# Expert products of a mixture of experts as three TensorE passes over weights split in two

**Trace summary.** The page is one execution under the profiler, slowest core; times in us unless marked ns, Lnnn a source line. Parts: engine busy times, 40 slices in busy tenths (PEclk is TensorE's granted clock), DMA queues, the critical chain, the costliest instruction groups (busy, mean ns, idle before and its releaser), DMA issues. The chain is left out here.

```text
span 5150.0 us, 46174 instructions
## 1 busy us (share of the span) xinstructions
PE 3952.3 (77%) x17990; PEld 2953.9 (57%) x17990; DVE 2391.2 (46%) x3864; ACT 1280.9 (25%) x2112; POOL 789.5 (15%) x500
## 2 busy tenths in 40 slices
PE   5869877484999885786747999697678699955578
PEld 3557766362555484675534555376566598834456
DVE  5542299535000035998552000252684205568844
ACT  2111111310000112665310000242553222222222
POOL 2302122010000001000000000021111332233311
PEclk6879988797999987999878999798888899977789
DMA  3232222344888521001365888421003422134341
GB/s 98 74 107 90 106 86 70 118 185 187 302 297 305 178 95 61 7 10 32 107 237 209 313 302 298 136 64 54 15 20 118 137 94 86 70 114 135 105 165 58
DMA packets 341712, 675.18 MB, mean 131 GB/s; under 512 B 57591, under 2 KB 191223, under 8 KB 336312
## 3 DMA queue, kind: packets, MB, share of 16 engines
q1 hardware_dynamic: 312168, 563.42, 31.5%
q0 software_dynamic: 29328, 108.81, 6.3%
HBM read 549.61 MB, written 122.55 MB: 131 GB/s over the span
## 5 line engine op out<-in xcount | busy, mean ns | idle before, releaser
L1483 PE MATMUL ps<-w,xT 128*128 128x384 f32 x2048 | 670.6, 489 | 3.2 <-DVE xT L1448 1.7
L1483 PEld LDWEIGHTS ps<-w,xT 128*128 128x128 f32 x2048 | 391.7, 191 | 282.3 <-issue 17.5
L1629 DVE TENSOR_TENSOR hid<-hid,ps 128x768 f32<-128x768 f32 x32 | 30.5, 955 | 968.7 <-PE ps L1483 968.7
L185 PE MATMUL ps<-uT_hi,w_hi 128*128 128x512 f32 (+1 forms) x976 | 387.3, 397 | 24.2 <-POOL w_lo L370 18.1
L186 PE MATMUL ps<-uT_lo,w_hi 128*128 128x512 f32 (+1 forms) x976 | 384.9, 394 | 0.0
L187 PE MATMUL ps<-uT_hi,w_lo 128*128 128x512 f32 (+1 forms) x976 | 384.9, 394 | 0.0
L1497 PE MATMUL ps<-w,hidT 128*128 128x512 f32 x768 | 338.1, 597 | 21.5 <-DVE hidT L1448 20.6
L185 PE MATMUL ps<-w_hi,y_hi 128*128 128x512 f32 x640 | 253.9, 397 | 84.1 <-DVE w_lo L370 84.1
L185 PE MATMUL ps<-w_hi,uT_hi 128*128 128x256 f32 x992 | 280.1, 282 | 24.8 <-POOL w_lo L370 18.1
L187 PE MATMUL ps<-w_hi,uT_lo 128*128 128x256 f32 x992 | 280.2, 282 | 0.0
L186 PE MATMUL ps<-w_lo,uT_hi 128*128 128x256 f32 x992 | 279.5, 282 | 0.0
(11 more groups left out here) (430 smaller groups left out, 7990.5 us busy)
## 6 DMA issues: line engine op xcount, KB each, us to landing
w<-in_exp_w_gate SPq DMA_DIRECT2D x64, 1536.0 KB, 10.5
w<-in_exp_w_up SPq DMA_DIRECT2D x64, 1536.0 KB, 9.8
w<-in_exp_w_down SPq DMA_DIRECT2D x64, 1536.0 KB, 10.4
w_raw<-in_ssd_w_in SPq DMA_DIRECT2D x21, 1024.0 KB, 5.9
rows<-csD SPq DMA_DIRECT2D x8, 2048.0 KB, 14.3
KD<-kst POOLq DMA_DIRECT2D x12, 1024.0 KB, 4.5
K<-KD SPq DMA_DIRECT2D x12, 1024.0 KB, 4.8
y_raw<-yD SPq DMA_DIRECT2D x24, 512.0 KB, 8.9
```

The lines of the kernel that those rows point to most:

```text
L185: e.matmul(out, a.hi, b.hi, start=start, stop=False)
L1483: m = e.matmul(ps[:, 2 + 2 * w + hf, 0:384], xT[x % 2][:, k, :], piece(name, x, k // 4)[:, k % 4, hf * 384:hf * 384 + 384], start=k == 0, ...
L1629: e.tensor_tensor(hv, hv, ps[:, 4:6, 0:384], ALU.mult).then_inc(*h_ready.inc())
```

**Starting point.**

| what | value |
|---|---|
| time, median of 3 runs | 5143.15 us (5139.75 to 5146.65) |
| profiled execution, its own time | 5151.77 us |
| its span | 5150.0 us |
| PE (TensorE matmul) busy | 3952.3 us (77%) |
| DVE (VectorE) busy | 2391.2 us (46%) |
| ACT (ScalarE) busy | 1280.9 us (25%) |
| POOL (GpSimd) busy | 789.5 us (15%) |
| DMA, three slices within the first expert loop | 302, 297 and 305 GB/s, 8 tenths of the DMA engines busy |

**Task.**

```python
def expert_choice_ffn(xn, w_router, w_gate, w_up, w_down):
    ...
    aff = jax.nn.softmax((xn @ w_router).astype(jnp.float32), axis=-1)
    g, idx = lax.top_k(jnp.swapaxes(aff, 1, 2), cap)
    bidx = jnp.arange(B)[:, None, None]
    xg = xn[bidx, idx]
    hid = jax.nn.silu(jnp.einsum('becd,edf->becf', xg, w_gate)) * jnp.einsum('becd,edf->becf', xg, w_up)
    y = jnp.einsum('becf,efd->becd', hid, w_down) * g[..., None].astype(xn.dtype)
    return jnp.zeros_like(xn).at[bidx, idx].add(y)
```

**Patch.**

```diff
-    NW = 11
+    NRAW, NSPLIT = 5, 4
...
-    wr = P.ring("w", NW, [128, 3072])
-    xT = P.ring("xT", 2, [128, 8, 128])
+    xr = P.ring("xr", 2, [128, 8, 128])
...
-    hid, hidT = P.ring("hid", 2, [128, 768]), P.ring("hidT", 2, [128, 6, 128])
-    x_in, c_in, w_in = P.dsems("x_in", 8), P.dsem("c_in"), P.dsems("w_piece", NW)
+    hid, hidT = P.sb("hid", [128, 768]), P.pair("hidT", [128, 6, 128])
+    xT = [P.pair("xT", [128, 8, 128]) for _ in range(2)]
+    raw = P.ring("w_raw", NRAW, [128, 2048])
+    wsp = [P.pair("w", [128, 2048]) for _ in range(NSPLIT)]
+    x_in, c_in, w_in = P.dsems("x_in", 8), P.dsem("c_in"), P.dsems("w_piece", NRAW)
...
+    for x in range(17):
+        if x < 16:
+            order += [(w, x, i) for w in "gu" for i in range(4)]
+        if x:
+            order += [("d", x - 1, i) for i in range(3)]
...
+    NP = len(order)
+    pooled = [n for n in range(NP) if n < NSPLIT or order[n][0] == "d"]
+    others = [n for n in range(NP) if n not in pooled]
...
-                e.wait_ge(*piece_used(*order[n - NW][0:2]))
-            e.dma_start(piece(w, x, i), src[:, i * k:(i + 1) * k, :]).then_inc(*w_in[n % NW].dma())
...
+                wait_lo(e, n - NRAW)
+            e.dma_start(blocks(raw[n % NRAW], n), src[:, 2 * i:2 * i + 2, :]).then_inc(*w_in[n % NRAW].dma())
...
+    def wait_lo(e, n):
+        e.wait_ge(*(w_lo0.at(pooled.index(n) + 1) if n in pooled else w_lo.at(others.index(n) + 1)))
+    def split_hi(e, n):
+        if n < NP:
+            e.wait_ge(*w_in[n % NRAW].landed(n // NRAW + 1))
+            if n >= NSPLIT:
+                e.wait_ge(*w_used.at(n - NSPLIT + 1))
+            w = width(n)
+            e.activation(wsp[n % NSPLIT].hi[:, 0:w], raw[n % NRAW][:, 0:w], ACT.Copy).then_inc(*w_hi.inc())
+    def split_lo(e, n, done):
+        if n < NP:
+            w, o = width(n), wsp[n % NSPLIT]
+            e.wait_ge(*w_hi.at(n + 1))
+            e.tensor_tensor(o.lo[:, 0:w], raw[n % NRAW][:, 0:w], o.hi[:, 0:w].bitcast(F32), ALU.subtract
+                            ).then_inc(*done.inc())
...
-    def up(e, x):
-        wait_turned(e, ("x", x))
-        e.wait_ge(*(h_ready.at(x) if x else gat_v.at(1)))
-        for w, name in enumerate("gu"):
...
+    def used(w, x):
+        return w_used.at(place[w, x, 2 if w == "d" else 3] + 1)
...
+    def hidden_mm(e, x):
+        e.wait_ge(*h_ready.at(x + 1))
+        e.wait_ge(*(xt_lo.at(2 * x + 4) if x < 15 else ht_lo.at(30)))
+        for b in range(2):
+            for j in range(3):
+                k = 3 * b + j
+                m = e.transpose(ps[:, b, j * 128:(j + 1) * 128], hid[:, k * 128:(k + 1) * 128], ident[:])
+            m.then_inc(*ht_mm.inc())
+    def product(e, n, left, k0, out, cols, first, last):
+        wait_lo(e, n)
+        w = wsp[n % NSPLIT]
+        for k in range(2):
             for hf in range(2):
-                for k in range(8):
-                    if hf == 0 and k % 4 == 0:
-                        landed(e, name, x, k // 4)
-                    m = e.matmul(ps[:, 2 + 2 * w + hf, 0:384], xT[x % 2][:, k, :],
-                                 piece(name, x, k // 4)[:, k % 4, hf * 384:hf * 384 + 384], start=k == 0, stop=k == 7)
-                m.then_inc(*up_mm.inc())
+                at = (2 * k + hf) * cols
+                m = mm3(e, out[:, hf, 0:cols], left[:, k0 + k, :], w[:, at:at + cols], first and k == 0, last and k == 1)
+        m.then_inc(*w_used.inc())
+    def up(e, x, w):
+        if w == "g":
+            e.wait_ge(*xt_lo.at(2 * x + 2))
+            e.wait_ge(*(h_silu.at(x) if x else gat_v.at(1)))
+        elif x:
+            e.wait_ge(*h_ready.at(x))
+        b = 2 if w == "g" else 4
+        for i in range(4):
+            product(e, place[w, x, i], xT[x % 2], 2 * i, ps[:, b:b + 2, :], 384, i == 0, i == 3)
     def down(e, x):
-        e.wait_ge(*h_ready.at(x + 1))
-        turn(e, ("h", x), hid[x % 2], 6)
-        wait_turned(e, ("h", x))
+        e.wait_ge(*ht_lo.at(2 * x + 2))
         if x:
             e.wait_ge(*y_ready.at(x))
-        for hf in range(2):
-            for k in range(6):
-                if hf == 0 and k % 3 == 0:
-                    landed(e, "d", x, k // 3)
-                m = e.matmul(ps[:, 6 + hf, :], hidT[x % 2][:, k, :], piece("d", x, k // 3)[:, k % 3, hf * 512:hf * 512 + 512],
-                             start=k == 0, stop=k == 5)
-            m.then_inc(*dn_mm.inc())
-    def turn_x(e, x):
-        e.wait_ge(*gx_in[x % 4].landed(x // 4 + 1))
-        turn(e, ("x", x), big[x % 4], 8)
+        for i in range(3):
+            product(e, place["d", x, i], hidT, 2 * i, ps[:, 6:8, :], 512, i == 0, i == 2)
...
         for x in range(16):
-            up(e, x)
+            up(e, x, "g")
+            if x:
+                hidden_mm(e, x - 1)
+            up(e, x, "u")
             if x + 1 < 16:
-                turn_x(e, x + 1)
+                tokens_mm(e, x + 1)
             if x:
                 down(e, x - 1)
+        hidden_mm(e, 15)
         down(e, 15)
...
+    def hidden_hi(e, x):
+        if x:
+            e.wait_ge(*used("d", x - 1))
+        for b in range(2):
+            e.wait_ge(*ht_mm.at(2 * x + b + 1))
+            e.activation(hidT.hi[:, 3 * b:3 * b + 3, :], blocks_of(b, 3), ACT.Copy).then_inc(*ht_hi.inc())
...
+    def silu(e, x):
+        e.wait_ge(*used("g", x))
+        if x:
+            e.wait_ge(*ht_mm.at(2 * x))
+        e.activation(hid[:].rearrange("p (a n) -> p a n", a=2), ps[:, 2:4, 0:384], ACT.Silu).then_inc(*h_silu.inc())
...
+        for n in range(NSPLIT):
+            split_hi(e, n)
+        tokens_hi(e, 0)
...
         for x in range(16):
-            e.wait_ge(*up_mm.at(4 * x + 2))
+            for i in range(4):
+                n = place["g", x, i]
+                if n >= NSPLIT:
+                    split_hi(e, n)
+                if x and i == 0:
+                    tokens_hi(e, x)
             if x >= 2:
-                e.wait_ge(*tr_mm.at(2 * turn_of["h", x - 2] + 2))
-            hv = hid[x % 2][:].rearrange("p (a n) -> p a n", a=2)
-            e.activation(hv, ps[:, 2:4, 0:384], ACT.Silu).then_inc(*h_silu.inc())
-            if x + 1 < 16:
-                if x >= 1:
-                    e.wait_ge(*up_mm.at(4 * x))
-                turned_a(e, ("x", x + 1), xT[(x + 1) % 2], 8)
+                rows_out(e, x - 2)
+            for i in range(4):
+                split_hi(e, place["u", x, i])
             if x:
-                rows(e, x - 1)
-        rows(e, 15)
...
-        turned_v(e, ("x", 0), xT[0])
+        tokens_lo(e, 0)
         for x in range(16):
-            hv = hid[x % 2][:].rearrange("p (a n) -> p a n", a=2)
-            e.wait_ge(*h_silu.at(x + 1))
-            e.wait_ge(*up_mm.at(4 * x + 4))
-            e.tensor_tensor(hv, hv, ps[:, 4:6, 0:384], ALU.mult).then_inc(*h_ready.inc())
-            if x + 1 < 16:
-                turned_v(e, ("x", x + 1), xT[(x + 1) % 2])
+            for i in range(4):
+                n = place["g", x, i]
+                if n >= NSPLIT:
+                    split_lo(e, n, w_lo)
+                if x and i == 0:
+                    gated(e, x - 1)
+                    tokens_lo(e, x)
+            for i in range(4):
+                split_lo(e, place["u", x, i], w_lo)
             if x:
-                if x >= 3:
-                    e.wait_ge(*dn_mm.at(2 * x - 4))
-                turned_v(e, ("h", x - 1), hidT[(x - 1) % 2])
-        e.wait_ge(*dn_mm.at(28))
-        turned_v(e, ("h", 15), hidT[1])
+                hidden_lo(e, x - 1)
+        gated(e, 15)
+        hidden_lo(e, 15)
...
+        for n in range(NSPLIT):
+            split_lo(e, n, w_lo0)
...
             if x + 2 < 16:
                 gather(e, x + 2)
             if x:
-                scatter(e, x - 1)
+                for i in range(3):
+                    split_lo(e, place["d", x - 1, i], w_lo0)
+                if x >= 2:
+                    scatter(e, x - 2)
+        for i in range(3):
+            split_lo(e, place["d", 15, i], w_lo0)
+        scatter(e, 14)
         scatter(e, 15)
```

More of the change, by code:

```diff
@@ L1383, in phase_moe @@
     xn_out, gx_in, sc_out = P.dsem("xn_out", "gdma"), P.dsems("gx_in", 4, "gdma"), P.dsem("sc_out", "gdma")
     x_rms, x_scaled = P.sem("x_rms"), P.sem("x_scaled")
-    tr_mm, tr_v, tr_a = P.sem("tr_mm"), P.sem("tr_v"), P.sem("tr_a")
-    lg_mm, lt_v, lt_a, lg_t = P.sem("lg_mm"), P.sem("lt_v"), P.sem("lt_a"), P.sem("lg_t")
+    r_mm, r_v, r_a = P.sem("r_mm"), P.sem("r_v"), P.sem("r_a")
+    lg_mm, lt_v, lt_a, lg_t, lg_s = P.sem("lg_mm"), P.sem("lt_v"), P.sem("lt_a"), P.sem("lg_t"), P.sem("lg_s")
@@ L1387, in phase_moe @@
     s_exp, s_aff, af_t, af_v = P.sem("s_exp"), P.sem("s_aff"), P.sem("af_t"), P.sem("af_v")
     top, tk_t, tok_v, gat_v = P.sem("top"), P.sem("tk_t"), P.sem("tok_v"), P.sem("gat_v")
-    up_mm, dn_mm = P.sem("up_mm"), P.sem("dn_mm")
-    h_silu, h_ready, y_ready = P.sem("h_silu"), P.sem("h_ready"), P.sem("y_ready")
```

(177 more changed lines are left out.)

**Effect.** Run time stayed within half a per cent, up by 0.18%.

The changed kernel takes 5153.72 us (median, 5143.33 to 5163.38) against 5143.3 us before: ratio 1.0018, 95% interval 1.0009 to 1.0026, about 10 us more in 5143. Of a gain from the cheaper products nothing is left. The profiled execution has a span of 5156.3 us.

What follows compares the result with a forecast made beforehand. The prediction took a 33 us path per expert through ScalarE, GpSimd's three remainders and TensorE's products as the bound, no gain: 5143 + 30 (loads) + 10 (routing) - 8 (first experts) = 5175, taken down to 5165 us, range 5065 to 5250.

Steps and rivals of the forecast that it cites:

- The path through GpSimd: Expert loops: ScalarE's first down piece 1.9 us, three GpSimd remainders 14.0 us, one VectorE piece between them 1.7 us; 17.6 us in all.
- the prediction's way to the other side: Expert loops: VectorE and GpSimd overlap better than in the earlier trace, kernel about 5060 us; faster was given 0.31.
- its path of 30.4 us: Expert loops: length of one expert's path if VectorE and GpSimd overlap better, for a kernel of about 5060 us.
- The expert before: Expert loops before the change: TensorE bounds an expert, 31.5 us of products and about 2 us of transposes and waits, some 33.3 us.
- The path after: Changed expert loops: 17.6 us to the remainders, then down, gate and up products, transposes and handoffs; 33 us, no gain.
- The loads, 30 us: Weight loads in the expert loops: five raw buffers bunch them on a busy DMA, 1 us per expert, 30 us.
- The routing, 10 us: Routing in each phase: GpSimd's first four remainders may hold it up, some 5 us per phase, 10 us in the sum.
- The 4 us that the first expert of a phase was to save: First expert of each phase: saves 4 us per phase, 8 us taken off in the sum.

**Why the prediction was nearly right on the path and too high in the sum.**

- **The main cause.** The three passes did make an expert's products cheaper: with half of the weight loads left out and no remainder on GpSimd in the loop, an expert takes 26.4 us, all of it TensorE's own work, where it took 34.5 us before the change. In the changed kernel it takes 34.8 us, because GpSimd writes the three remainders of a down matrix one after the other in 15.1 us; in the expert looked at, TensorE stood idle for 2.0, 1.5 and 3.0 us, each time until one of them was written. With these remainders moved to VectorE and nothing else changed, the kernel took 5004.2 us, 0.9719 of the time before, where the change as it is takes 1.0018. That is about 150 us. Against the kernel before, the waits for GpSimd, with the late loads that follow from them, ate the whole gain, and the change came out 10 us slower.

- **The path through GpSimd, as predicted.** The prediction put ScalarE's first piece of down and GpSimd's three remainders, with one VectorE piece between them, at 17.6 us; measured from 1511.69 to 1528.83 us, they are 17.1. It had seen in the trace of before that a VectorE instruction stands still while GpSimd works on SBUF. In the changed kernel VectorE's gate remainder takes 4.37 us instead of 1.76, GpSimd's third 6.08 instead of 4.6. The Trainium skill, "SBUF — State Buffer", section "Who interferes with whom", states that a VectorE instruction with two SBUF inputs contends with a GpSimd instruction that reads SBUF, and that the port pair they share is an exclusive lock; the trace agrees, with both numbers. With VectorE made to wait for GpSimd's third remainder, GpSimd's three took 13.6 us, and the kernel 5141.6 us (0.9984 of before against 1.0018, 0.34% less). So the prediction's way to the other side, about 5060 us if the two engines overlapped better, was not reached without the turn either; its path of 30.4 us has no working, since its own terms without the VectorE piece make about 31.3. That run also put off the gate remainders, and with them the up loads, so it doesn't say how much of the rest is GpSimd's own length.

- **The expert before, mis-sized.** The prediction added 31.5 us of products and about 2 us of transposes and waits to 33.3 us (the two make 33.5). From one scatter to the next it is 34.5 us: in that time (1364.0 to 1398.5 us) TensorE was busy for 32.9 us and idle for 1.6, so the transposes and waits were 3.0 us, not 2. Over 32 experts the 1.2 us are 38 us. Against the true 34.5 us a path of 33 us, which the prediction called no gain, would have gained 1.5 us in each expert.

- **The path after, short by the clock.** The prediction took 2.8 us for the last down product, the rate at the full clock. After three waits the clock was granted at 0.50, and the product ran from 1528.89 to 1534.18 us, 5.3 us. By itself this costs nothing, though, since another wait stands behind it: idle products in the waits held the clock at 1.00, and the kernel took 5157.9 us, not less, with ScalarE's waits for up loads grown from 28.4 to 51.4 us in 400. With the loads halved they gave about 19 us; there the idle products themselves kept TensorE busy for 397.9 of 400 us, so this is the least that the clock costs.

- **The loads, 30 us, half right.** They do cost time, and more: with half of the weight loads left out from the fifth expert on the kernel took 5115.7 us (0.9929 of before against 1.0018), 46 us less than as changed, 1.9 us for each of 24 experts. A raw buffer is loaded again only when its remainder has been written, so the loads of the next up matrix start when GpSimd ends its third (1528.87 us after 1528.83). They then come back into the path ahead of GpSimd. The prediction let the first down piece follow the end of the first up product. In the expert looked at, that product ended at 1509.3 us, and ScalarE began the piece only at 1511.69: it writes in order, and its last piece of up had waited for its load until 1508.87, though the last gate product, which frees the split buffer for it, had ended at 1506.5. So a step made faster behind GpSimd's third remainder can be lost in waiting for these loads.

- **The routing, 10 us, didn't come.** GpSimd's first four remainders ran from 1163.68 to 1177.29 us, beside VectorE's search for the top tokens, whose MAX8 instructions took 1216 ns with it and without it. The first expert product starts at 1234.21 us, against 1234.12 before; in the second phase it follows the last scatter of the first by 944.5 us, against 943.8. The same section of the Trainium skill says that a VectorE instruction with one SBUF input, outside certain fast modes, doesn't contend with GpSimd, and this trace agrees. The prediction had seen the stall on an instruction with two SBUF inputs, and charged it to a search whose MAX8 has one.

- **The sum.** Predicted were 22 us more; measured 10, with an interval of 5 to 13. Two steps failed. The expert of before was taken 1.2 us too short, because its transposes and waits were put at 2 us where they are 3.0. And the routing was charged with 10 us that it didn't pay. The path after, 34.8 and 34.55 us in the two loops against the predicted 33 and 1 for the loads, took back more than half of the first, through the loads (46 us against 30) and the clock, which the prediction did not reckon with. So the number came out as near as it did partly because errors cancel. In the profiled executions the first loop, from its first product to its last scatter, went from 554.5 to 557.6 us, the second from 554.4 to 555.9. The 4 us that the first expert of a phase was to save did come: in the first loop VectorE's product of the hidden rows starts at 1252.87 us instead of 1257.32. No loop is shorter for it; the end of the loop probably takes it back, where GpSimd writes six remainders one after another, for the last two experts (1755.70 to 1784.69 us).

What stays open: how the 150 us divide between GpSimd's length, the turns with VectorE and the late loads that it causes, and what more split or raw buffers would have given, which no run tried. With VectorE writing the remainders all three change at once, and with the loads halved as well 235 us were gained over the changed kernel (0.9561 against 1.0018), more than the 150 and the 46 of each alone.

**What to carry to other kernels.**

When the work of a fast engine is made cheaper by giving new work to others, the price is the longest row of new pieces that must come one after another on one engine with few buffers behind it; here three pieces of 4.6 us took back all that the products saved (34.8 us per expert, and 29.5 with these pieces on VectorE). Measure the period before from an event that occurs once per round (a scatter, a load), not from the sum of the busy times: the sum was 1.2 us short in 34.5. A ring whose buffers are freed by the slow engine hands its delay on to the loads, so that mending another step (the clock, a turn) shows little (0 and 17 us here) until the loads are mended too. And idle work that fills a wait can become the limit: a run with it shows only the least that the wait cost.

**What the runs showed of the hardware.**

- VectorE's remainders of 1536 columns took 1.76 us alone and 2.27 us on the mean in the changed kernel; with the remainders of down on VectorE too, so that GpSimd has none in the loop, 1.75 us. VectorE's instructions with one input from PSUM (0.68 us) and MAX8 (1.22 us) were not lengthened beside GpSimd.
- The scatter's instruction on GpSimd took 1.58 us before and 2.91 us in the changed kernel, when it came right behind a remainder while VectorE wrote one of its own; right behind a remainder at the end of the loop (1769.52 us), where VectorE wrote none, it took 1.56 us.
- TensorE's clock went to 0.50 in an expert in which TensorE had waited for 2.0, 1.5 and 3.0 us; with idle products of 128 columns in these waits it stayed at 1.00 through the loop.
